# Late routing of two quarters, cached values in another buffer, and expert rows read in pairs of blocks

## The chip, the cores and the metric

The kernel runs on one core of a Trainium2 chip. The time is the device time of one launch, in microseconds (us). The engines are TensorE (PE, with its weight loads as PEld), VectorE (DVE), ScalarE (ACT), GpSimd (POOL) and SyncE (SP). Each runs its own instructions in order; they meet at semaphores. DMAs are issued by SP (hardware queue q1) and by POOL (software queue q0) and run on the same 16 DMA engines.

## The reference, cut to what matters

One layer of an encoder step, in float32, for 256 new tokens of a prompt (two tiles of 128) and 128 tokens of running streams (8 streams x 16, the third tile, "sample"):

```
h = rmsnorm(x);  proj = h @ w_in                     # branch A and B heads, index heads, gates
oA = attention over the top-k keys that an indexer picks   (sample: 128 cached keys a stream)
oB = attention over a band of keys with a learned bias     (sample: 128 cached keys a stream)
x  = x + (sigmoid(gA) * (oA @ w_br_a) + sigmoid(gB) * (oB @ w_br_b)) @ w_out
h2 = rmsnorm(x);  q = h2 @ w_pq                      # 8 heads, two halves of 128
s1, s2 = q1 @ c1.T, q2 @ c2.T                        # 128 keys each
top 16 of s1, top 16 of s2, top 16 of their 256 sums # expert e = 128 * i1 + i2, of 16384
g = softmax(top sums);  a = gelu(u[e] . h2)          # 128 (head, k) slots a token
y = x + sum over slots of g * a * v[e]
```

u and v have 16384 rows of 1024 floats each.

## The kernel before, in words

A first part (to about 185 us) computes tile 0 up to its normalized h2. From there on the program is ordered by **rows**. POOL gathers row n: for slot k of a tile, each of the 128 tokens gets its own row of u (512 KB in all, 4 KB a token) by one indirect DMA into one of six buffers. VectorE multiplies it with h2 and sums it into `dots` (L1606, one instruction of 1.22 us). There are 384 such rows (tiles 0, 1, sample). Then 128 rows of v for the sample are gathered, scaled by the weight and added to x (L1611). Everything else is laid between the rows: each piece of work is a generator that yields a **step** m, and each engine sends it on when it has come to row 4m. So step 64 is row 256, the first of the sample. The plan (`ROUTE`, `DENSE`, `QUERY`, `SAMPLE_AT`) is written by hand, with the same steps on all engines; nothing is reordered when the kernel runs, and an engine that waits holds back all that stands behind it.

**Routing.** `route(t)` on VectorE handles the 8 heads in four quarters of two heads. A quarter has seven pieces, half a step apart (`route_at`): best 8 of the scores, next 8, their sums, next 8 of the sums, places, experts (`routed`), and the softmax sum after an exp of ScalarE (`softmax_exps`). Scores come from TensorE into PSUM and are copied by ScalarE (`queries`, L849) into `sc`. POOL needs quarter q of tile t routed before row 128t + 32q.

**Rows of v for tiles 0 and 1** are not gathered. When a tile's weights are known (`weights`), the expert's two halves and the weight are turned (three transposes at L1232, copies at L875, L876), and a dense array of 128 tokens x 16384 experts is built: `dense[t][i2, token, i1]`. A group of 4 tokens takes four one-hots on VectorE (L1593), four Abs and one Relu on ScalarE (L914, L917), four small matmuls on TensorE (L1244) and a copy by ScalarE into the arena (`put`, L899). 32 groups a tile: tile 0 at steps 44 to 61, tile 1 at steps 65 to 73. At the end TensorE reads all of v once: 128 **blocks** of 128 rows, each 128 x 1024, four matmuls of 512 columns for the two tiles and two halves, 8 instructions a block in the trace (L1261). SP loads a block (512 KB, 4 KB a partition, L570) into one of four places in `ring0`, when the block four before it is used up. The product begins when all 64 groups are put and the sample's four score banks are copied. Rows of the sample's u (from step 73 on) and v go on beside it.

**Memory.** The arena is divided by hand: `raw` (0 to 2047) holds two loads of cached keys, `kcT` (2048 to 4095) them turned, `vc` (4096 to 6143) two loads of cached values. `dense[0]` is arena 0 to 16383, so a group of tile 0 may be put only when its place is free (`ORDER` and the waits in `put`); `dense[1]` is 16384 to 32767 and covers `sc` and the routing space.

**Cached values.** For the sample each pair of heads needs a load of cached keys (k0 to k7) and of values (v0 to v7), in runs of 512 bytes. Load n goes to place n % 2 and waits until load n - 2 is used.

Of the kernel before, what the change touches and what calls it, by code (L numbers as in the profile page):

```python
# [14 lines left out]
P = 128  # L15
# [34 lines left out]
BLOCKS = 128  # L50
VBLOCKS = 4
TOKENS = 4
# [66 lines left out]
def route_at(first, last=3):  # L119
# [3 lines left out]
ROUTE = [[[-7, -7, -5, -5, -3, -3, 0]] + [route_at(2, 4), route_at(6), route_at(13.5)],  # L123
         [route_at(m) for m in (27.5, 31, 34.5, 39.5)],
         [route_at(m) for m in (52.5, 55.5, 58.5, 61.5)]]

# [3 lines left out]

ORDER = [[28, 29, 30, 31] + list(range(8)) + list(range(12, 20)) + list(range(8, 12)) + [20, 21, 27] + list(range(22, 27)),
         list(range(TGROUPS))]
# [12 lines left out]
def build(nc, i, o):  # L145

    with ExitStack() as ctx:  # L147
# [25 lines left out]
        ident = sb("ident", [P, P])  # L173
        ropet = sb("ropet", [P, 2, TILES, HD // 2])
        ropei = sb("ropei", [P, 2, TILES, ID // 2])
        gain = sb("gain", [P, D])
        hgain = sb("hgain", [P, 4, HD])
        igain = sb("igain", [P, ID])
        own = sb("own", [P, P])
# [76 lines left out]
        prob = part(22528, 2048)  # L256
        cand = part(24576, QH * SUMS).rearrange("p (h k) -> p h k", h=QH)
        pick = part(24848, 512).bitcast(BF16).rearrange("p (j k n) -> p j k n", j=PEER_K, k=PEER_K)
        far = part(25360, 32).rearrange("p (h k) -> p h k", h=QH)
        sk = part(25392, 32).bitcast(U32).rearrange("p (h k) -> p h k", h=QH)  # L260
        found1 = part(25424, 64).rearrange("p (n s) -> p n s", s=2)
        qT_sample = chunks(part(25600, 512), PAIRS)
# [16 lines left out]
        rowbuf = rows_ring[:, :].rearrange("p (s c) -> p s c", s=ROWS)  # L279
        vblock = ring0[:, :].rearrange("p (s c) -> p s c", s=VBLOCKS)  # L280

# [149 lines left out]
        def _(sp):  # L431
# [54 lines left out]
            def cache_load(what, n):  # L486

                br, hp = divmod(n, PAIRS)
                src = i[f"cache_{'ab'[br]}_{what}"][0].rearrange("b k h d -> k b (h d)")[:, :, hp * P:hp * P + P]
                if n >= 2:  # L490

                    b2, hp2 = divmod(n - 2, PAIRS)
                    if what == "k":
                        sp.wait_ge(to(C, "transposed"), batch(C, "cache", b2, hp2, 1) + 1)
                    else:
                        sp.wait_ge(to(C, "pv_done"), b2 * PAIRS + hp2 + 1)
                dst = raw if what == "k" else vc
                sp.dma_start(dst[:, n % 2], src).then_inc(S(f"{what}cache_in{n % 2}"), 16)
# [192 lines left out]
        def _(act):  # L691
# [141 lines left out]
            def queries(L):  # L833

                for q in range(4):
                    for k in range(QG):
                        if k % 2 == 0:
                            yield query_at(L.name, q, k // 2, 1)
                        act.wait_ge(to(L, "query_done"), QG * q + k + 1)

                        if q:
                            act.wait_ge(to(L, "score_done"), q)
                        act.activation(L.pqT[:, k, :], L.query_banks[k % 2][:, 0:P], ACT.Copy).then_inc(
                            to(L, "query_copied"), 1)
                    yield query_at(L.name, q, 2, 1)
                    act.wait_ge(to(L, "score_done"), q + 1)
                    if q == 0 and L is not A:
                        act.wait_ge(S("routed"), 4 * L.tile)
                    act.activation(sc[:, QG * q:QG * q + QG, :], chunks(L.score_banks[q % len(L.score_banks)], QG),  # L849
                                   ACT.Copy).then_inc(to(L, "router_copied"), 1)  # L850

            def softmax_exps(t):
# [15 lines left out]
            def dense_weights(t):  # L868
# [9 lines left out]
                def put(g):  # L878
# [4 lines left out]
                    if t == 0 and g == 0:  # L883
                        act.wait_ge(to(B, "score_done"), 4)
                        act.wait_ge(S("state_stored"), 16 * 15)
                    elif t == 0 and first == 0:
                        act.wait_ge(to(C, "pair_scored"), 2 * PAIRS)
                    elif t == 0 and first == 12 * TOKENS:
                        act.wait_ge(to(C, "logits_read"), 2)
                    elif t == 0 and first == 8 * TOKENS:  # L890
# [12 lines left out]
                for g in range(TGROUPS):  # L903
# [15 lines left out]
                    if g:  # L919
# [5 lines left out]
                                         softmax_exps(SAMPLE), gelus(0), dense_weights(0), gelus(1), dense_weights(1),  # L925
                                         gelus(SAMPLE))]
            start_laid(between)
# [6 lines left out]
        def _(pe):  # L934
# [137 lines left out]
            def values(L, br):  # L1072
# [9 lines left out]
                for hp in range(PAIRS):  # L1082
# [5 lines left out]
                    pe.wait_ge(to(L, "transposes_copied"), batch(L, "prob", br, hp) + 1)  # L1088
                    n = br * PAIRS + hp
                    if L is C:  # L1090
                        pe.wait_ge(S(f"vcache_in{n % 2}"), 16 * (n // 2 + 1))
                    for odd in range(2):
# [11 lines left out]
                        for b in range(STREAMS):  # L1104
                            ins = pe.matmul(out[:, b * NEW:b * NEW + NEW], vc[:, n % 2, b, HD * odd:HD * odd + HD],
                                            probT[:, hp % 2, p0 + b * NEW:p0 + b * NEW + NEW], start=False,
# [149 lines left out]
            pe.wait_ge(S("dense_put"), 2 * TGROUPS)  # L1256
            for b in range(BLOCKS):
                pe.wait_ge(S(f"block_in{b % VBLOCKS}"), 16 * (b // VBLOCKS + 1))
                for t in range(SAMPLE):
                    for half in range(2):  # L1260
                        ins = pe.matmul(wide[:, 2 * t + half, :], dense[t][:, :, b],  # L1261
                                        vblock[:, b % VBLOCKS, half * 512:half * 512 + 512],
                                        start=b == 0, stop=b == BLOCKS - 1)
                ins.then_inc(S("block_used"), 1)


        @block.vector
        def _(v):
# [244 lines left out]
            def route(t):  # L1513

                L, scores = LANES[t], sc
                for q in range(4):
                    at = ROUTE[t][q]
                    keyed = [lambda n: scores[:, QG * q + n, :], lambda n: rtop[:, n, :]]
                    paired = [lambda n: cand[:, n, :], lambda n: sv[:, n, :]]
# [53 lines left out]
            def weights(t):  # L1573
# [43 lines left out]
            v.sem_inc(S("y_ready"), 1)  # L1617
            v.wait_ge(S("block_used"), BLOCKS)
            for t in range(SAMPLE):
# [44 lines left out]
```

## Time and profile before

| what | value |
|---|---|
| time, median of 3 runs (lowest to highest) | 1447.33 us (1446.6 to 1452.55) |
| profiled execution: time, span | 1450.86 us, 1449.0 us |
| busy: PE, DVE, POOL, ACT | 1164.9, 992.3, 644.2, 294.4 us |
| matmuls of the v product (L1261) | 1024, 442.1 us |
| rows of u on DVE (L1606) | 384, 459.5 us |
| rows of v on DVE (L1611) | 128, 164.5 us |
| gathers of u, of v: busy on POOL | 470.7 us, 127.7 us |
| one-hots on ACT (L914), DVE (L1593, arena) | 81.0 us, 36.5 us |
| DMA | 460.63 MB, mean 318 GB/s; q0 271.66 MB, q1 188.14 MB |

The profile is of one execution. Busy times of engines run side by side and don't add up to the span. An idle time is put down to what ended it ("<-"). DMA share is the mean busy share of the 16 DMA engines; it can read slightly over 1.

### The profile page before, as it was taken

How to read it: one execution, taken by the hardware profiler on the slowest of the kernel's cores; microseconds unless marked ns; L12 is line 12 of the kernel's file. 1: busy time of each engine (PE TensorE's matmuls, PEld its weight loads, DVE VectorE, ACT ScalarE, POOL GpSimd, SP SyncE). 2: the span in 40 equal slices, each digit the busy share in tenths (PEclk: the TensorE clock that was granted, in tenths of full speed). 3: DMA queues.
4: the chain of work that ended last, by engine and by line, in shares of the span. 5: the costliest groups of instructions: out<-in, count | busy, mean ns of one | idle time of the engine just before them, and what ended most of it. 6: DMA issues, size and time to landing. Idle time of an engine off the chain costs nothing. (4 is left out here: it accounts for less than half of the span.)

```text
span 1449.0 us, 12990 instructions
## 1 busy us (share of the span) xinstructions
PE 1164.9 (80%) x4321; PEld 793.3 (55%) x4321; DVE 992.3 (68%) x2236; ACT 294.4 (20%) x715; POOL 644.2 (44%) x570
## 2 busy tenths in 40 slices
PE   6999898874589877884766662378999999999998
PEld 3444763332256676643445552365666666666665
DVE  3521367897867696886676999998656666666665
ACT  1240210103301121230344343595000000000000
POOL 2100052347445553554454444656445454444452
PEclk9999999987768786895786785567999999999999
DMA  9976497667989969998698667777999999999997
GB/s 334 331 282 231 150 343 269 235 231 266 372 273 348 373 227 336 348 344 334 233 359 278 240 194 244 249 225 249 410 409 409 409 409 410 409 409 409 409 407 318
DMA packets 167059, 460.63 MB, mean 318 GB/s; under 512 B 14880, under 2 KB 36816, under 8 KB 166736
## 3 DMA queue, kind: packets, MB, share of 16 engines
q0 software_dynamic: 74784, 271.66, 50.6%
q1 hardware_dynamic: 92208, 188.14, 35.1%
q8 instruction: 34, 0.56, 0.2%
q14 instruction: 33, 0.27, 0.0%
HBM read 453.41 MB, written 6.34 MB: 317 GB/s over the span
## 5 line engine op out<-in xcount | busy, mean ns | idle before, releaser
L673 POOL DMA_INDIRECT rows_ring<-in_peer_u,expert x384 | 470.7, 1226 | 445.8 <-DVE dots L1606 348.2
L1606 DVE CUSTOM_DVE_ANT_0 rows_ring<-rows_ring,arena 128x1024 f32<-128x1024 f32 x384 | 459.5, 1222 | 132.4 <-DMA rows_ring<-in_peer_u,expert 129.8
L1261 PE MATMUL wide<-ring,arena 128*128 128x512 f32 x1024 | 442.1, 595 | 0.7 <-issue 0.7
L1261 PEld LDWEIGHTS wide<-ring,arena 128*128 128x128 f32 x1024 | 302.5, 296 | 139.9 <-issue 3.9
L1611 DVE SCALAR_TENSOR_TENSOR x<-rows_ring,dots,x 128x1024 f32<-128x1024 f32 x128 | 164.5, 1285 | 97.1 <-DMA rows_ring<-in_peer_v,expert 95.6
L673 POOL DMA_INDIRECT rows_ring<-in_peer_v,expert x128 | 127.7, 997 | 133.5 <-DVE x L1611 129.4
L914 ACT ACTIVATE hot<-iota,turned 128x128 f32<-128x128 f32 x256 | 81.0, 389 | 0.1
L945 PE MATMUL transB<-ident,arena 128*128 128x128 f32 x165 | 32.9, 330 | 29.5 <-ACT arena L706 17.1
L706 ACT ACTIVATE arena<-transB 128x512 f32<-128x512 f32 (+2 forms) x44 | 24.7, 565 | 149.8 <-PE transB L945 146.1
L1244 PE MATMUL accumA<-arena,hot 128*128 128x128 f32 x128 | 25.0, 357 | 35.0 <-ACT hot L917 25.4
L1244 PE MATMUL transA<-arena,hot 128*128 128x128 f32 x128 | 25.8, 365 | 30.6 <-ACT hot L917 23.8
L970 PE MATMUL accumA<-ring,arena 128*128 128x512 f32 (+1 forms) x96 | 43.0, 608 | 9.0 <-ACT arena L727 6.8
L945 PE MATMUL transA<-ident,arena 128*128 128x128 f32 x94 | 20.7, 352 | 34.4 <-DVE arena L1275 8.3
L591 POOL TENSOR_SCALAR ssh<-ssh 128x8 f32<-128x8 f32 (+3 forms) x10 | 5.0, 503 | 97.3 <-DVE ssh L1333 83.0
L1209 PE MATMUL wide<-arena 128*128 128x128 f32 x320 | 42.8, 301 | 0.8 <-ACT arena L706 0.8
L1244 PEld LDWEIGHTS accumA<-arena,hot 128*128 128x128 f32 x128 | 21.6, 255 | 39.3 <-ACT hot L917 27.7
L945 PEld LDWEIGHTS transB<-ident,arena 128*128 128x128 f32 x165 | 22.5, 166 | 37.5 <-ACT arena L706 21.1
L1209 PEld LDWEIGHTS wide<-arena 128*128 128x128 f32 x320 | 42.3, 218 | 1.1 <-issue 1.1
L1244 PEld LDWEIGHTS transA<-arena,hot 128*128 128x128 f32 x128 | 22.2, 261 | 34.4 <-ACT hot L917 26.6
L917 ACT ACTIVATE hot<-hot 128x512 f32<-128x512 f32 x64 | 40.3, 630 | 2.0
L591 POOL TENSOR_SCALAR ssx<-ssx 128x1 f32<-128x1 f32 x6 | 1.8, 297 | 86.3 <-ACT rows_ring L694 72.6
L1593 DVE TENSOR_SCALAR arena<-iota,turned 128x128 f32<-128x128 f32 x128 | 36.5, 356 | 5.2 <-PE accumA L1244 4.3
(273 smaller groups left out, 1568.4 us busy)
## 6 DMA issues: line engine op xcount, KB each, us to landing
ring<-in_peer_v SPq DMA_DIRECT2D x128, 512.0 KB
arena<-in_w_in SPq DMA_DIRECT2D x15, 2048.0 KB, 16.3
ring<-in_w_in SPq DMA_DIRECT2D x9, 2048.0 KB
arena<-in_w_pq SPq DMA_DIRECT2D x7, 2048.0 KB, 10.8
ring<-in_w_pq SPq DMA_DIRECT2D x5, 2048.0 KB
arena<-in_w_out SPq DMA_DIRECT2D x4, 2048.0 KB, 7.9
arena<-in_w_br_a SPq DMA_DIRECT2D x3, 2048.0 KB, 7.6
ring<-in_w_br_b SPq DMA_DIRECT2D x3, 2048.0 KB
```

The costliest lines, as they stand in the source:

```text
L673: pool.indirect_dma_start(rowbuf[:, n % ROWS, :], None, u_rows if n < U_ROWS else v_rows, index).then_inc(S(f"rows{n % ROWS}"), 16)
L706: ins = act.activation(dst, src, ACT.Copy)
L914: act.activation(hot2[:, n % 2, j * P:j * P + P], iota[:, :], ACT.Abs, bias=turned[:, 1, tok:tok + 1]).then_inc(S("apart"), 1)
L917: act.activation(hot2[:, n % 2, :], hot2[:, n % 2, :], ACT.Relu, bias=1.0, scale=-1.0).then_inc(S("hot2_ready"), 1)
L945: ins = pe.transpose(L.trans[n % count][:, m * P:m * P + P], src, ident[:, :])
L970: ins = pe.matmul(accum[u % 2][:, 0:GROUPS[g][2]], L.hT[:, c, :], slot_weights(G.name, name)[:, c, :], start=c == 0, stop=c == DC - 1)
L1209: ins = pe.matmul(L.query_banks[k % 2][:, 0:P], slot_weights(L.name, f"pq{q}")[:, c, k * P:k * P + P], L.h2T[:, c, :], start=c == 0, stop= ...
L1244: ins = pe.matmul(built[(g + 1) % 2][:, j * P:j * P + P], hot2[:, n % 2, j * P:j * P + P], hot1[t][:, n % 2, j * P:j * P + P], start=True, ...
L1261: ins = pe.matmul(wide[:, 2 * t + half, :], dense[t][:, :, b], vblock[:, b % VBLOCKS, half * 512:half * 512 + 512], start=b == 0, stop=b = ...
L1593: ins = v.tensor_scalar(hot1[t][:, n % 2, j * P:j * P + P], iota[:, :], turned[:, 0, tok:tok + 1], turned[:, 2, tok:tok + 1], ALU.is_equal ...
L1606: v.tensor_tensor_reduce(row, row, h2[:, t, :], 1.0, 0.0, ALU.mult, ALU.add, dots[:, t, k:k + 1]).then_inc(S("row_used"), 1)
L1611: v.scalar_tensor_tensor(out=x1[:, SAMPLE, :], in0=row, scalar=dots[:, SAMPLE, k:k + 1], in1=x1[:, SAMPLE, :], op0=ALU.mult, op1=ALU.add). ...
```

## The change

Three things, and what they entail.

- **Order of work.** Tile 1's last quarter is routed from step 42 (39.5 before), the sample's quarters from 53, 57.5, 75, 80 (52.5, 55.5, 58.5, 61.5). The sample's last two score banks stay in PSUM until tile 1's keys are turned, and are copied by `late_scores` into `keys` and into the rope and gain tables (now one tensor, `tables`); the two quarters use `hot2` as routing space, after all 64 groups are built. `dense[1]` may be put when 10 quarters are routed.
- **Cached values.** v6 and v7 go into `raw`, when keys 6 and 7 are turned, and are loaded behind gate1; the groups' order in `dense[0]` changes with it.
- **Pairs of blocks.** A load reads 256 rows of v, 8 KB a partition: partition p gets rows 2p and 2p + 1 of the pair. Two places of 1 MB. Expert e is now in pair e >> 8, partition (e >> 1) & 127, block e & 1 of the pair; the two numbers are computed in `weights(t)` in seven more instructions.

```diff
-ROUTE ...  [route_at(m) for m in (27.5, 31, 34.5, 39.5)],
-           [route_at(m) for m in (52.5, 55.5, 58.5, 61.5)]]
+ROUTE ...  [route_at(m) for m in (27.5, 31, 34.5, 42)],
+           [route_at(m) for m in (53, 57.5, 75, 80)]]
-ORDER = [[28, 29, 30, 31] + list(range(8)) + list(range(12, 20)) + list(range(8, 12)) + [20, 21, 27] + ...
+ORDER = [[28, 29, 30, 31] + list(range(4, 8)) + list(range(12, 20)) + list(range(4)) + list(range(8, 12)) + ...
+        def scores_at(t, q):
+            if t < SAMPLE or q < 2:
+                return sc[:, QG * q:QG * q + QG, :]
+            flat = keys[...].rearrange("p t n s -> p (t n s)") if q == 2 else tables[:, 0:512]
+            return flat.rearrange("p (g k) -> p g k", g=QG)
...
# sync: cache_load
+                    elif n < 6:
+                        sp.wait_ge(to(C, "pv_done"), b2 * PAIRS + hp2 + 1)
                     else:
-                        sp.wait_ge(to(C, "pv_done"), b2 * PAIRS + hp2 + 1)
-                dst = raw if what == "k" else vc
+                        sp.wait_ge(to(C, "transposed"), batch(C, "cache", 1, hp, 1) + 1)
+                dst = raw if what == "k" or n >= 6 else vc
...
             for name in ("gate1", "gate2", "gate3"):
                 weights("sample", name)
+                if name == "gate1":
+                    cache_load("v", 6)
+                    cache_load("v", 7)
             sp.wait_ge(to(C, "gate_done"), 4)
             x_load(SAMPLE)
             for name in ("br_a", "br_b"):
                 weights("sample", name)
-            cache_load("v", 6)
-            cache_load("v", 7)
...
-            for b in range(BLOCKS):
-                if b >= VBLOCKS:
-                    sp.wait_ge(S("block_used"), b - VBLOCKS + 1)
-                sp.dma_start(vblock[:, b % VBLOCKS, :], i["peer_v"][0, b * P:b * P + P, :]).then_inc(
-                    S(f"block_in{b % VBLOCKS}"), 16)
+            for b in range(BLOCKS // 2):
+                if b >= VPAIRS:
+                    sp.wait_ge(S("pair_used"), b - VPAIRS + 1)
+                src = i["peer_v"][0, 2 * b * P:2 * b * P + 2 * P, :].rearrange("(p j) c -> p (j c)", j=2)
+                sp.dma_start(vpair[:, b % VPAIRS, :], src).then_inc(S(f"pair_in{b % VPAIRS}"), 16)
...
# scalar
+            def late_scores():
+                for q in (2, 3):
+                    yield DENSE[1][0]
+                    act.wait_ge(S("turned"), 2)
+                    act.wait_ge(to(C, "score_done"), q + 1)
+                    act.activation(scores_at(SAMPLE, q), chunks(C.score_banks[q % 2], QG), ACT.Copy).then_inc(
+                        to(C, "router_copied"), 1)
...
-                        act.wait_ge(S("routed"), 12)
+                        act.wait_ge(S("routed"), 10)
...
# vector: route(t)
                     yield at[2]
+                    if late:
+                        v.wait_ge(S("built"), 2 * TGROUPS)
...
-                    found = found1[:, :, :] if t == SAMPLE else keys[:, t, part, :]
+                    found = found1[:, :, :]
...
# vector: weights(t), tiles 0 and 1
-                    step(v.tensor_tensor(part, part, gate[:, t, q * w:q * w + w], ALU.mult), "weights_ready")
+                    step(v.tensor_tensor(part, part, gate[:, t, :], ALU.mult))
+                    high, low, e = keys[:, t, :, 0], keys[:, t, :, 1], expert[:, t, :]
+                    bits = gate[:, t, :].bitcast(U32)
+                    step(v.tensor_scalar(bits, e, 1, 127, ALU.logical_shift_right, ALU.bitwise_and))
+                    step(v.tensor_copy(low, bits))
+                    step(v.tensor_scalar(bits, e, 8, None, ALU.logical_shift_right))
+                    step(v.tensor_copy(high, bits))
+                    step(v.tensor_scalar(e, e, 1, None, ALU.bitwise_and))
+                    step(v.tensor_copy(gate[:, t, :], e))
+                    step(v.scalar_tensor_tensor(out=high, in0=high, scalar=2.0, in1=gate[:, t, :], op0=ALU.mult,
+                                                op1=ALU.add), "weights_ready")
```

## Rows read from the trace of the kernel before

**Rows 1.** Chain of waits, in order of time: start us, us, what

```profile
922.74 0.22 DVE dots L1581
...
1001.32 442.10 PE wide L1261 x1024
```

**Rows 2.** Windows of PE: from:to, us, PE busy, PEclk, DMA share, GB/s

```profile
1020.00:1440.00 420.00, 420.00 (x980) 1.00 1.02 406
```

**Rows 3.** Windows, busy of PE, PEld, DVE, ACT, POOL, then clock, DMA share, GB/s

```profile
792.10:913.60 121.50, 57.48 (x360) 53.42 (x360) 118.29 (x420) 49.31 (x130) 57.28 (x44) 0.72 0.68 227
...
924.50:1001.00 76.50, 55.44 (x256) 47.62 (x256) 73.73 (x198) 73.28 (x194) 44.08 (x34) 0.68 0.72 232
```

**Rows 4.** Timeline of VectorE: start us, us, line, ..., [idle before <-releaser]

```profile
695.93 0.19 DVE L1568 TENSOR_REDUCE esum<-sv 128x2 f32<-128x32 f32 x1 [20.40 <-ACT sv L856]
...
703.42 1.22 DVE L1477 TENSOR_TENSOR arena<-wide,arena 128x1024 f32<-128x1024 f32 x1 [4.47 <-PE wide L1122]
```

**Rows 5.** Timeline of TensorE at the sample's second values

```profile
683.93 0.66 PE L1102 MATMUL accumB<-arena 128*64 128x128 f32 x2 [19.86 <-DMA arena<-in_cache_b_v]
```

**Rows 6.** Timeline of SyncE, 600 to 700

```profile
614.74 0.37 SPq L440 DMA_DIRECT2D arena<-in_w_in  x1
...
657.27 13.75 SPq L498 DMA_DIRECT2D arena<-in_cache_b_v  x2
```

**Rows 7.** DMA queues, 669.6 to 677.6: packets, MB, share of 16 engines

```profile
q0 software_dynamic: 643, 2.33, 74.0%
q1 hardware_dynamic: 638, 0.86, 29.7%
```

**Rows 8.** One window, VectorE: all its work, L1606 alone, L1593 alone

```profile
824.95:858.80 33.85, 32.98 (x116) 0.76 0.68 228
...
824.95:858.80 33.85, 14.23 (x24) 0.76 0.68 228
...
824.95:858.80 33.85, 6.69 (x24) 0.76 0.68 228
```

**Rows 9.** Waits of VectorE, 696.6 to 792.2: us in total, times, longest

```profile
DVE rtop L1506 <- ACT arena L849: 8.2, 1, 8.2
DVE rows_ring L1606 <- DMA rows_ring<-in_peer_u,expert: 7.8, 6, 4.5
```

**Rows 10.** The product run's window, VectorE: L1606 alone, L1611 alone

```profile
1001.30:1443.40 442.10, 107.20 (x176) 0.99 1.01 401
...
1001.30:1443.40 442.10, 164.45 (x128) 0.99 1.01 401
```

**Rows 11.** Timeline of VectorE, the last rows of v

```profile
1436.21 5.46 DVE L1611 SCALAR_TENSOR_TENSOR x<-rows_ring,dots,x 128x1024 f32<-128x1024 f32 x4 [1.28 <-DMA rows_ring<-in_peer_v,expert]
```

**Rows 12.** Instructions of lines L849 and L1581: ns min/median/max

```profile
L849 ACT ACTIVATE arena<-wide x8: 597/597/597, 169.0 to 873.5; 128x512 f32<-128x512 f32 x8
...
L1581 DVE TENSOR_TENSOR dots<-dots,gate x6: 185/188/291, 596.4 to 1191.8; 128x32 f32<-128x32 f32 x4, 128x128 f32<-128x128 f32 x2
```

**Rows 13.** Timeline of SyncE in the product run

```profile
1007.41 0.33 SPq L570 DMA_DIRECT2D ring<-in_peer_v  x1
...
1010.84 17.49 SPq L570 DMA_DIRECT2D ring<-in_peer_v  x6
...
1100.11 27.80 SPq L570 DMA_DIRECT2D ring<-in_peer_v  x9
```

**Rows 14.** DMA queue of SyncE, 1009.1 to 1013.5

```profile
q1 hardware_dynamic: 143, 0.52, 31.8%
```

**Rows 15.** DMA queue of SyncE, 1014.3 to 1017.6

```profile
q1 hardware_dynamic: 141, 0.52, 39.9%
```

**Rows 16.** DMA queues, 1093.3 to 1095.8

```profile
q1 hardware_dynamic: 133, 0.52, 51.7%
q0 software_dynamic: 140, 0.51, 51.4%
```

**Rows 17.** Page, part 2: DMA packets of the whole execution by size

```profile
DMA packets 167059, 460.63 MB, mean 318 GB/s; under 512 B 14880, under 2 KB 36816, under 8 KB 166736
```

More of the change, by code:

```diff
@@ L50 @@
 BLOCKS = 128
-VBLOCKS = 4
+VPAIRS = 2
 TOKENS = 4
@@ L123 @@
 ROUTE = [[[-7, -7, -5, -5, -3, -3, 0]] + [route_at(2, 4), route_at(6), route_at(13.5)],
-         [route_at(m) for m in (27.5, 31, 34.5, 39.5)],
-         [route_at(m) for m in (52.5, 55.5, 58.5, 61.5)]]
+         [route_at(m) for m in (27.5, 31, 34.5, 42)],
+         [route_at(m) for m in (53, 57.5, 75, 80)]]
 DENSE = [(35, 44, 1.8), (64.5, 65, 4)]
-ORDER = [[28, 29, 30, 31] + list(range(8)) + list(range(12, 20)) + list(range(8, 12)) + [20, 21, 27] + list(range(22, 27)),
+ORDER = [[28, 29, 30, 31] + list(range(4, 8)) + list(range(12, 20)) + list(range(4)) + list(range(8, 12)) + [20, 21, 27] + list(range(22, 27)),
          list(range(TGROUPS))]
@@ L173, in build @@
         ident = sb("ident", [P, P])
-        ropet = sb("ropet", [P, 2, TILES, HD // 2])
-        ropei = sb("ropei", [P, 2, TILES, ID // 2])
+        tables = sb("tables", [P, 576])
+        ropet = tables[:, 0:192].rearrange("p (a t d) -> p a t d", a=2, t=TILES)
+        ropei = tables[:, 192:288].rearrange("p (a t d) -> p a t d", a=2, t=TILES)
+        hgain = tables[:, 288:544].rearrange("p (n d) -> p n d", n=4)
+        igain = tables[:, 544:576]
         gain = sb("gain", [P, D])
-        hgain = sb("hgain", [P, 4, HD])
-        igain = sb("igain", [P, ID])
         own = sb("own", [P, P])
@@ L256, in build, with routing_space @@
         prob = part(22528, 2048)
[L257 to L261, printed above, removed]
+        def routing_space(ap):
+            return (ap[:, 0:272].rearrange("p (h k) -> p h k", h=QH),
+                    ap[:, 272:784].bitcast(BF16).rearrange("p (j k n) -> p j k n", j=PEER_K, k=PEER_K),
+                    ap[:, 784:816].rearrange("p (h k) -> p h k", h=QH),
+                    ap[:, 816:848].bitcast(U32).rearrange("p (h k) -> p h k", h=QH),
+                    ap[:, 848:912].rearrange("p (n s) -> p n s", s=2))
+        space = routing_space(part(24576, 912))
+        late_space = routing_space(hot2[:, :, :].rearrange("p s c -> p (s c)"))
+        def scores_at(t, q):
+            if t < SAMPLE or q < 2:
+                return sc[:, QG * q:QG * q + QG, :]
+            flat = keys[:, :, :, :].rearrange("p t n s -> p (t n s)") if q == 2 else tables[:, 0:512]
+            return flat.rearrange("p (g k) -> p g k", g=QG)
         qT_sample = chunks(part(25600, 512), PAIRS)
@@ L845, in queries @@
                     yield query_at(L.name, q, 2, 1)
+                    if L is C and q >= 2:
+                        continue
                     act.wait_ge(to(L, "score_done"), q + 1)
@@ L848, in queries @@
                         act.wait_ge(S("routed"), 4 * L.tile)
[L849 removed]
+                    act.activation(scores_at(L.tile, q), chunks(L.score_banks[q % len(L.score_banks)], QG),
                                    ACT.Copy).then_inc(to(L, "router_copied"), 1)
+            def late_scores():
[5 more added lines that the diff above has]
+                        to(C, "router_copied"), 1)
             def softmax_exps(t):
@@ L885, in put @@
                         act.wait_ge(S("state_stored"), 16 * 15)
-                    elif t == 0 and first == 0:
+                    elif t == 0 and first == 4 * TOKENS:
                         act.wait_ge(to(C, "pair_scored"), 2 * PAIRS)
@@ L889, in put @@
                         act.wait_ge(to(C, "logits_read"), 2)
-                    elif t == 0 and first == 8 * TOKENS:
+                    elif t == 0 and first == 0:
                         act.wait_ge(to(C, "pv_done"), 2 * PAIRS)
@@ L1089, in values @@
                     n = br * PAIRS + hp
+                    cached = vc if n < 6 else raw
                     if L is C:
@@ L1104, in values @@
                         for b in range(STREAMS):
-                            ins = pe.matmul(out[:, b * NEW:b * NEW + NEW], vc[:, n % 2, b, HD * odd:HD * odd + HD],
+                            ins = pe.matmul(out[:, b * NEW:b * NEW + NEW], cached[:, n % 2, b, HD * odd:HD * odd + HD],
                                             probT[:, hp % 2, p0 + b * NEW:p0 + b * NEW + NEW], start=False,
@@ L1256, in _ @@
             pe.wait_ge(S("dense_put"), 2 * TGROUPS)
[L1257 to L1264, printed above, removed]
+            for b in range(BLOCKS // 2):
+                pe.wait_ge(S(f"pair_in{b % VPAIRS}"), 16 * (b // VPAIRS + 1))
+                for n in range(2 * b, 2 * b + 2):
+                    for t in range(SAMPLE):
+                        for half in range(2):
+                            c0 = n % 2 * D + half * 512
+                            ins = pe.matmul(wide[:, 2 * t + half, :], dense[t][:, :, n],
+                                            vpair[:, b % VPAIRS, c0:c0 + 512], start=n == 0, stop=n == BLOCKS - 1)
+                ins.then_inc(S("pair_used"), 1)
         @block.vector
@@ L1513, in route @@
             def route(t):
-                L, scores = LANES[t], sc
+                L = LANES[t]
                 for q in range(4):
                     at = ROUTE[t][q]
-                    keyed = [lambda n: scores[:, QG * q + n, :], lambda n: rtop[:, n, :]]
+                    late = t == SAMPLE and q >= 2
+                    scores = scores_at(t, q)
+                    cand, pick, far, sk, found1 = late_space if late else space
+                    keyed = [lambda n: scores[:, n, :], lambda n: rtop[:, n, :]]
                     paired = [lambda n: cand[:, n, :], lambda n: sv[:, n, :]]
@@ L1580, in weights @@
                     part = dots[:, t, q * w:q * w + w]
-                    step(v.tensor_tensor(part, part, gate[:, t, q * w:q * w + w], ALU.mult), "weights_ready")
+                    if t == SAMPLE:
+                        step(v.tensor_tensor(part, part, gate[:, t, q * w:q * w + w], ALU.mult), "weights_ready")
+                        continue
+                    step(v.tensor_tensor(part, part, gate[:, t, :], ALU.mult))
[9 more added lines that the diff above has]
+                                                op1=ALU.add), "weights_ready")
             def dense_weights(t):
```

6 lines of the change are left out of this document (3 added, 3 removed).

## The prediction

> **What bounds the kernel now.** I read the chain of waits first. Its last piece is one unbroken run of TensorE's 1024 product matmuls, 442.1 us from 1001.3 [rows 1]; between 1020 and 1440 TensorE is busy all the time [rows 2]. So the end is the start of that run + 442 + 5.6 us (last additions and stores, to the span's end at 1449.0). The run starts when tile 1's dense weights are built, 924.5 to 1001, with ScalarE busy for 73.3 of 76.5 us [rows 3]; that waits for VectorE to finish tile 1's rows and weights, at 922.7 [rows 1]. Before it, from 792.1 to 913.6, VectorE is busy for 118.3 of 121.5 us [rows 3]: there a microsecond of VectorE is a microsecond of the end. Further back VectorE isn't full, it stands still: 20.4 us for an exp of ScalarE, then 4.5 us for a branch product [rows 4]. ScalarE is late because TensorE stood for 19.86 us for one cached value load [rows 5], which SyncE issued at 657.3 (the next at 670.7) [rows 6]. The last phase needs one more view, the DMA: it is full there, 406 GB/s at a share of 1.02 [rows 2].
>
> **Part 1, cached values 6 and 7 loaded earlier, into the free key buffers.** The load now waits for the transposes of keys 6 and 7 (steps 32.5 and 34), not for the values' own buffer, and is there long before step 40: TensorE's 19.9 us go. On SyncE's queue load 7 now stands ahead of gate2's weights, issued at 614.7 [rows 6]: its wait holds them some 2 us, and its 1024 small packets go first. I take 2 us of delay for the gate products (bounds: 0, if the gate weights have slack, and 12, the time of 1024 such packets at the 638 in 8 us of [rows 7]). Sample x and the branch weights keep their place. VectorE then takes up branch product a at 703.4 - 17.9 = 685.5, since ScalarE is no longer caught either: **-17.9 us**.
>
> **Part 2, tile 1's last quarter from step 39.5 to 42.** A quarter costs the window of one less its rows and one-hots [rows 8]: 33.85 - 14.23 - 6.69 = 12.9 us. Five of its seven pieces, 8 us, now come behind step 43, on VectorE's path; taken out in front they bring nothing, for VectorE waits there. They cover some 2 of the 7.8 us that it later waits for gathered rows [rows 9]: **+6**.
>
> **Part 3, the sample's first two quarters a little later.** VectorE waits 8.2 us for ScalarE's copy of the first scores [rows 9]. Half a step later, two rows and a one-hot group (2 x 1.19 + 1.12 = 3.5 us by [rows 8]) fill part of it: **-3.5**. The second quarter moves within the full stretch: 0.
>
> **Part 4, the sample's last two quarters behind step 75.** They leave the full stretch: 2 x 12.9 = -25.8. What is late next there? A row with its share of one-hots then takes VectorE (2 x 1.19 + 0.9 x 1.12)/2 = 1.7 us, and 524,288 B in 1.7 us are 308 GB/s, where the DMA brought 227 [rows 3] and can bring 406; ScalarE was busy for 49 and TensorE for 57 of 121.5 us. Two 2 MB weight loads pass as well, so I give back 2.5 us for late gathers: **-23.3**. The quarters come back at steps 75 to 83, in the product run, where VectorE is busy with rows for 107 + 164 of 442 us [rows 10]: 216 rows, one in 2.04 us. 12 rows hide 12 x 0.8 = 10 of a quarter's 12.9; 3 us a quarter delay the rows, which end at 1441.7 [rows 11], 1.7 before TensorE: about 2 us at the end if nothing else changes. The new wait for all 64 groups (step 76) lies 3 steps behind the last one-hot; behind it stand VectorE's rows and through them POOL's gathers, with six buffers in hand. Score copies 2 and 3 wait until the keys are turned; behind them on ScalarE stands only the building.
>
> **Part 5, added at the turn of tile 1.** Seven chained VectorE operations split the expert's number behind the last product, on the chain of [rows 1]. No row has this kind at this size. Below: the 128x32 form of that product, 0.19 us; above: its 128x128 form, 0.29, and 0.04 between steps [rows 12]: 1.3 to 2.3, I take 1.8, as the size is 128x128 but most rows of that line lie low. Two 128x512 copies of ScalarE, 0.6 each [rows 12], now stand ahead of its first one-hot: 1.2. Tile 0's seven come at step 34, ahead of waits that cover them. **+3.0.** The packed constant tables are the same DMAs; in the new order of groups the wait for the values (done near step 41) meets group 17 at step 53. Without that cover ScalarE would stand.
>
> The run so starts at -17.9 + 6 - 3.5 - 23.3 + 3.0 = **-36** us, near 965.
>
> **Part 6, pairs, two in flight.** TensorE's work is the same: blocks are asked for every (27.80 - 0.33)/8 = 3.43 us [rows 13], a pair is 6.87. But a buffer is asked for again only when its pair is used, and needed 6.87 us later; a block had 10.3 us. What does a load take beside the gathers? SyncE issues at 1007.4 and 1010.8 [rows 13]. The first's packets (143 with completions) lie in 1009.1 to 1013.5 [rows 14], the second's 141 in 1014.3 to 1017.6 [rows 15]: 3.5 us ahead, 3.3 of transfer, 6.8 for 512 KB. Later 128 packets of v pass beside 140 of the gathers in 2.5 us [rows 16]: the queues share packet by packet, and they do so with unequal sizes (638 of mostly 512 B against 643 [rows 7]). A pair has 128 packets, if its rows of 8 KB stay whole; the page's 323 packets of 8 KB and over [rows 17] leave room for the 128 bias rows of 8,224 B and the 128 of 12,288 B, so I take that. Then 1.05 MB + 0.52 MB of gathers at 409 GB/s take 3.85 us; with 3.5 ahead and 0.4 for completion and wake-up 7.75, 0.9 more than there is. With two buffers the wait falls on every second pair: 6.87 + 7.75 = 14.6 us for two. It lasts while rows are gathered: 216 x 0.524 MB at the 265 GB/s that two pairs in 14.6 us (144 GB/s) leave, 427 us, 29 double pairs x 0.9 = 26; I take **+25**, as the first pairs are there. Ends: 0, if the start is as short as the first block's 1.7 us (5.9 in all), and +57, if the queues share by bytes: 3.5 + 5.1 + 0.4 = 9.0, 2.1 us each, 27 times.
>
> The Trainium skill speaks for the pairs (DMA: Bandwidth & Descriptors, "Anatomy of one DMA"): for GpSimd's path it fits 2.0 us plus bytes over 436 GB/s, and "Rules for kernel authors" asks for 1 MiB or more per DMA. An estimate by that fit is 3.2 us for a block and 4.4 for a pair, hidden in 6.87, and the sum would have no stall. For a block beside gathers the trace does not agree: 6.8 us.
>
> **Sum.** -36 + 25 = -11 us on the profiled 1450.86, which is 3.5 above the median of 1447.33: forecast **1436**.
>
> **Rivals.**
> (a) *Pairs come in time.* For it: the first block started after 1.7 us, and TensorE never waits today. Against: the second took 6.8 us for half the bytes. -36 + 2 (rows late) = -34: 1413.
> (b) *The other side: late pairs eat more than all the rest gives.* The place is the product run, the price (load - 6.87) for each of some 28 double pairs; it decides from 6.87 + 36/28 = 8.15 us a load, above which the kernel is slower. At 9.0: +57, net +21: 1468. For it: a semaphore needs the slowest of 16 engines, and one load of twice the bytes has not been seen beside gathers. Against: the equal packet counts.
> (c) *VectorE's freed time isn't passed on.* It meets the next wait (branch or output weights, gathers at half the bandwidth), or the full stretch becomes bound by gathers. If half of parts 1 to 4 comes, the start gains 18 and stalls take 18 to 25: 1447 to 1454. For it: 7.8 us of waits for gathers already [rows 9]. Against: 227 GB/s in the full stretch.
> That loads, order or steps would not change as the diff says has no chance.
>
> **Chances.** A measurement of this kernel tells 0.5%, 7.2 us. The forecast's case 0.45 (own range 1425 to 1448): 0.37 faster, 0.08 same. (a) 0.18, faster. (c) 0.18: 0.13 same, 0.05 slower. (b) 0.19: 0.01 same, 0.18 slower. Faster 0.55, same 0.22, slower 0.23. The range takes in (a) and most of (b): 1408 to 1464.
>
> **What would show it.** Right: no wait of TensorE for cache_b_v, none of 20 us at VectorE's sum of exps; a product run that starts at 960 to 970 and lasts 460 to 475 us, with waits of about 0.9 us for v loads at every second pair, which stop when the rows end, well before TensorE. Wrong: a run of 442 (a), of over 490 (b), a start after 980 (c). If ScalarE's building takes over 79 us from the turn, part 5 was mis-sized.

## The result and the profile after

| | time, median (lowest to highest) | span | product run of TensorE |
|---|---|---|---|
| before | 1449.94 us (1446.6 to 1452.74) | 1449.0 | 1001.3 to 1443.4, 442.1 |
| after | 1466.83 us (1463.88 to 1467.93) | 1466.1 | 969.8 to 1460.5, 490.7 |
| forecast | 1436 (range 1408 to 1464) | | near 965, 460 to 475 |

The ratio is 1.0114, 95% interval 1.0082 to 1.0146: slower by 1.1%, where faster by some 0.8% (11 us) was forecast, and outside the range. The median before stands at 1449.94 us here, with one run more than the 1447.33 that the forecast started from. The product run starts 31.5 us earlier (36 were forecast) and takes 48.6 us longer (25 were forecast).

The page of the kernel after:

```profile
span 1466.1 us, 12943 instructions
PE 1171.2 (80%) x4321; PEld 783.7 (53%) x4321; DVE 994.2 (68%) x2250; ACT 298.9 (20%) x719; POOL 700.9 (48%) x570
...
GB/s 336 343 279 218 137 360 269 248 188 289 369 285 345 359 232 351 294 363 372 334 332 254 243 299 269 228 275 397 390 414 411 410 403 413 414 413 412 316 163 137
...
PE 43%; DMA 23%; DVE 17%; ACT 10%; POOL 4%; issue 2%; SPq 0%; DVEq 0%; ACTq 0%; POOLq 0%
...
L1296 PE MATMUL wide<-ring,arena 128*128 128x512 f32 x1024 | 460.2, 607 | 31.2 <-DMA ring<-in_peer_v 30.5
L1296 PEld LDWEIGHTS wide<-ring,arena 128*128 128x128 f32 x1024 | 299.5, 297 | 191.6 <-DMA ring<-in_peer_v 60.5
...
L1674 DVE TENSOR_TENSOR x<-wide,x 128x1024 f32<-128x1024 f32 x2 | 2.4, 1220 | 76.7 <-PE wide L1296 76.7
...
ring<-in_peer_v SPq DMA_DIRECT2D x64, 1024.0 KB, 7.9
```

The first row of L1296 answers to [rows 1, 2]: the product matmuls, which nothing held up before, now wait 30.5 us for v, and their weight loads wait 60.5. A pair's load takes 7.9 us to landing. The GB/s drop from 412 to 137 in the last slices, and VectorE waits 76.7 us before the last additions: the gathered rows, which ended 1.7 us before TensorE [rows 11], now end long before it. Two windows of the product run, until the last row and behind it (columns as in [rows 3]), say the same:

```profile
970.00:1383.00 413.00, 382.50 (x844) 246.55 (x845) 294.68 (x443) 5.98 (x9) 273.01 (x211) 0.99 1.01 402
1383.00:1460.00 77.00, 77.00 (x181) 52.67 (x179) 0.83 (x1) 0.00 (x0) 0.00 (x0) 1.00 0.41 143
```

While rows are gathered, TensorE is idle for 30.5 of 413 us, at a DMA share of 1.01; behind them it is busy all the time and 143 GB/s are enough. The chain of waits shows the pattern (start us, us, what):

```profile
1150.72 7.89 DMA ring<-in_peer_v
1158.65 7.25 PE wide L1296 x16
1165.92 9.49 DMA ring<-in_peer_v
...
1214.62 8.05 DMA ring<-in_peer_v
1222.72 7.25 PE wide L1296 x16
1229.99 9.25 DMA ring<-in_peer_v
...
1369.82 7.88 DMA ring<-in_peer_v
1377.74 82.79 PE wide L1296 x192
```

One cycle is a load, then its pair's 16 matmuls, then the next load into the place that they free. The other place's pair is used inside that load and never appears; it waits too at times, 7 times for 3.2 us in all, against 26 waits and 27.2 us before the chain's pairs. From 1150.72 to 1369.82 there are 14 such cycles, 15.65 us each, for two pairs that need 2 x 6.87 = 13.74. From the run's start to 1377.74 TensorE takes 408.0 us for 52 pairs, 50.7 more than 52 x 6.87. The last 192 matmuls (12 pairs) follow without a wait.

### The profile page after: what moved, and what is told of

The parts are those of the page before. It is cut to its first block, busy times and chain, and to the rows that moved or that the text cites. A ratio compares the mean times of both kernels' runs of the same rounds, so it can differ in the third digit from the quotient of the medians.

```text
span 1466.1 us, 12943 instructions
## 1 busy us (share of the span) xinstructions
PE 1171.2 (80%) x4321; PEld 783.7 (53%) x4321; DVE 994.2 (68%) x2250; ACT 298.9 (20%) x719; POOL 700.9 (48%) x570
## 2 busy tenths in 40 slices
DMA packets 157842, 460.62 MB, mean 314 GB/s; under 512 B 13856, under 2 KB 35792, under 8 KB 149328
## 3 DMA queue, kind: packets, MB, share of 16 engines
q1 hardware_dynamic: 82992, 188.14, 34.5%
## 4 chain that ended last, share of the span: by engine, by line
PE 43%; DMA 23%; DVE 17%; ACT 10%; POOL 4%; issue 2%; SPq 0%; DVEq 0%; ACTq 0%; POOLq 0%
PE wide L1296 19%; DMA ring<-in_peer_v 14%; DVE rows_ring L1660 6%; DMA rows_ring<-in_peer_u,expert 5%; ACT hot L946 4%; PE wide L1242 2%; POOL rows_ring L694 2%; PE accumB L1023 2%; DMA arena<-in_w_in 2%; ACT hot L949 2%; PE wide L1097 2%; PE accumB L1002 2%; PE accumA L1242 1%; PE wide L1063 1%; ACT arena L931 1%
## 5 line engine op out<-in xcount | busy, mean ns | idle before, releaser
L694 POOL DMA_INDIRECT rows_ring<-in_peer_u,expert x384 | 489.4, 1274 | 389.5 <-DVE dots L1660 278.5
L1296 PE MATMUL wide<-ring,arena 128*128 128x512 f32 x1024 | 460.2, 607 | 31.2 <-DMA ring<-in_peer_v 30.5
L1296 PEld LDWEIGHTS wide<-ring,arena 128*128 128x128 f32 x1024 | 299.5, 297 | 191.6 <-DMA ring<-in_peer_v 60.5
L694 POOL DMA_INDIRECT rows_ring<-in_peer_v,expert x128 | 166.8, 1303 | 74.9 <-DVE x L1665 50.0
L1674 DVE TENSOR_TENSOR x<-wide,x 128x1024 f32<-128x1024 f32 x2 | 2.4, 1220 | 76.7 <-PE wide L1296 76.7
L1277 PE MATMUL accumA<-arena,hot 128*128 128x128 f32 x128 | 23.3, 339 | 30.5 <-ACT hot L949 17.0
L977 PEld LDWEIGHTS transA<-ident,arena 128*128 128x128 f32 x94 | 13.6, 181 | 51.3 <-issue 11.8
```

The source lines that it names most:

```text
L694: pool.indirect_dma_start(rowbuf[:, n % ROWS, :], None, u_rows if n < U_ROWS else v_rows, index).then_inc(S(f"rows{n % ROWS}"), 16)
L977: ins = pe.transpose(L.trans[n % count][:, m * P:m * P + P], src, ident[:, :])
L1277: ins = pe.matmul(built[(g + 1) % 2][:, j * P:j * P + P], hot2[:, n % 2, j * P:j * P + P], hot1[t][:, n % 2, j * P:j * P + P], start=True, ...
L1296: ins = pe.matmul(wide[:, 2 * t + half, :], dense[t][:, :, n], vpair[:, b % VPAIRS, c0:c0 + 512], start=n == 0, stop=n == BLOCKS - 1)
```

## The experiments

Before's median was 1452.58 us beside the first four experiments, 1452.01 beside the next four and 1448.91 beside the last.

**Which part costs, which part gives.** e1 keeps the pair numbering and its seven instructions, but loads each pair as two halves of 512 KB into four places. e2 is the change without pairs: blocks, numbering and loads as before. e3 keeps the two places of 1 MB and fills each by two DMAs of 4 KB rows. e4 is the kernel before with the pairs alone.

```diff
# e1, from after (e2 besides has block n = rows 128 n on, and no seven instructions)
-            for b in range(BLOCKS // 2):
-                if b >= VPAIRS:
-                    sp.wait_ge(S("pair_used"), b - VPAIRS + 1)
-                sp.dma_start(vpair[:, b % VPAIRS, :], src).then_inc(S(f"pair_in{b % VPAIRS}"), 16)
+            for n in range(BLOCKS):
+                if n >= 4:
+                    sp.wait_ge(S("block_used"), n - 3)
+                src = ...rearrange("(p j) c -> p j c", j=2)[:, n % 2, :]
+                sp.dma_start(vblock[:, n % 4, :], src).then_inc(S(f"block_in{n % 4}"), 16)
# e3, from after
+                for j in range(2):
+                    sp.dma_start(vpair[:, b % VPAIRS, j * D:j * D + D], src[:, j, :])...
```

> The changed kernel with its numbering of experts kept, but each pair loaded as two halves (row 2p, then row 2p + 1; 512 KB, 4 KB a partition) into four places that are each freed after their own eight matmul instructions. Theory A (two places leave a load only 6.87 us, and beside the gathers it takes some 8.4 us from release to the next matmul): the waits go, the product run is 442 to 444 us as before the change, the time about 1418 us. Rival B (the pairwise rows or their numbering cost time themselves, by strided reads or slower loads): the run stays above 460 us, 1440 us or more. Rival C (the run is longer because two quarters of routing now lie in it): it stays near 490 us, about 1466 us.

Measured: 1420.41 us (1419.44 to 1421.35), ratio 0.9793 (0.9753 to 0.9832). Its matmuls, its loads, and the end on VectorE's timeline:

```profile
L1295 PE MATMUL wide<-ring,arena 128*128 128x512 f32 x1024 | 439.8, 593 | 0.7 <-issue 0.7
...
ring<-in_peer_v SPq DMA_DIRECT2D x128, 512.0 KB, 6.8
```
```profile
1402.27 9.62 DVE L1665 SCALAR_TENSOR_TENSOR x<-rows_ring,dots,x 128x1024 f32<-128x1024 f32 x7 [1.28 <-DMA rows_ring<-in_peer_v,expert]
1412.04 2.36 DVE L1674 TENSOR_TENSOR x<-wide,x 128x1024 f32<-128x1024 f32 x2
```

The whole stall is gone with the pair loads, and the numbering costs the run nothing. The end passes to the rows: TensorE ends at 1409.3, the last additions start at 1412.0, 2.7 us later.

> The change without its third part: late routing and the cached values' new place stay, blocks and the seven splitting operations are as before the change. Theory A: run of 442 us, which starts 1 to 2 us earlier than the changed kernel's 969.8, so 1415 to 1418 us, and faster than the kernel before by 31 to 34 us. Rival C (the late quarters in the run cost): above 1440 us. Against e1 it prices the seven operations: 1.8 us by the prediction, nothing if they are hidden.

Measured: 1414.94 us (1410.76 to 1416.24), ratio 0.9746 (0.9703 to 0.9789), the best of all and faster than both kernels. Its chain:

```profile
966.25 441.34 PE wide L1293 x1024
1407.59 0.02 issue
1407.61 1.23 DVE x L1657
```

One unbroken run again, as in [rows 1], 35.1 us earlier. Between e2 and after lies the pairs' price: 52 us of time, 49 of it in the run, the rest in its later start (969.8 against 966.25). e1 has the seven instructions too and starts at 969.5, 3.3 us behind e2, where 1.8 was expected for them.

> The changed kernel with each pair still released and awaited as a whole (two places of 1 MB), but loaded by two DMAs of 4 KB rows, 256 packets for 128. Theory A with sharing packet by packet: a pair then needs 1.05 MB beside 1.05 MB of gathers, 5.1 us for 3.85, so two pairs take 1.3 us longer than the 15.5 us of the changed kernel, rows end sooner, and the run is about 510 us: 1487 us. If the queues share by bytes: no difference, 1467 us. If 8 KB packets are slow in themselves: faster than 1460 us.

Measured: 1503.37 us (1499.83 to 1512.16), ratio 1.0382 (1.0329 to 1.0436).

```profile
L1298 PE MATMUL wide<-ring,arena 128*128 128x512 f32 x1024 | 464.0, 611 | 58.9 <-DMA ring<-in_peer_v 58.1
```

The same bytes in twice the packets give the run 31 us more (522 against 491), where about 510 us was expected. That fits queues that share the engines packet by packet: with 256 packets of 4 KB a pair needs twice as many turns as with 128 of 8 KB. It isn't all of the 31 us: the second DMA is issued 0.33 us behind the first, and this stands in each cycle of e3's chain, which takes 16.7 us at 1197.86 for the 15.65 of after. So the pairs' packets of 8 KB did help; it is the two places that hurt.

> The kernel before with the third part alone: pairs, two in flight, and the seven operations. Theory A: the run starts 2 us later than before (about 1003) and takes 490 us instead of 442: about 1500 us. Rival C (routing in the run is part of the 49 us): less than 1485 us.

Measured: 1498.33 us (1496.35 to 1502.29), ratio 1.0323 (1.0281 to 1.0365). The matmuls of e4, and the last lines of its chain:

```profile
L1263 PE MATMUL wide<-ring,arena 128*128 128x512 f32 x1024 | 456.7, 604 | 33.4 <-DMA ring<-in_peer_v 32.7
```
```profile
1397.20 7.25 PE wide L1263 x16
1404.47 7.58 DMA ring<-in_peer_v
1412.10 82.79 PE wide L1263 x192
```

The run takes 489.4 us, starting at 1005.5 (+4.2, with the seven instructions, and 1.8 us more of waiting for the cached value). So the longer run comes with the pairs, whatever stands before them. 1412.10 - 1005.47 = 406.6 us for the 52 pairs, 408.0 in after.

**The early parts one by one.** e5 has the late routing alone, e6 the cached values' place alone.

```diff
# e6, from before
-                    else:
+                    elif n < 6:
                         sp.wait_ge(to(C, "pv_done"), b2 * PAIRS + hp2 + 1)
+                    else:
+                        sp.wait_ge(to(C, "transposed"), batch(C, "cache", 1, hp, 1) + 1)
-                dst = raw if what == "k" else vc
+                dst = raw if what == "k" or n >= 6 else vc
# and cache_load("v", 6), cache_load("v", 7) behind gate1; groups' order with it
```

> e2 without the cached values' new place: only the late routing steps and the later score copies are left of the change; v6 and v7 wait again for the values' own buffer. By the prediction's parts: the stall of some 20 us of TensorE returns, and with tile 1's last quarter now at step 42 it hits VectorE at the branch product instead of at the softmax sum. Theory A (part 1 is worth its 18 us less the 6 of part 2 and what fills waits): the product run starts at 980 to 986, 1430 us. Rival D (all of the gain comes from the late quarters; the cached load was hidden by work that VectorE had left): 1415 to 1420 us.

Measured: 1436.01 us (1433.51 to 1438.38), ratio 0.9885 (0.9857 to 0.9914); the run starts at 988.2 (-13.1), 2 us behind the 980 to 986 expected, and takes 442.1. TensorE waits 22.9 us for the cached value again, and VectorE now has its wait at the branch product:

```profile
710.81 1.22 DVE L1506 TENSOR_TENSOR arena<-wide,arena 128x1024 f32<-128x1024 f32 x1 [21.67 <-issue]
```

> The kernel before with the second part alone: v6 and v7 into the key buffers behind gate1's weights, and the order of groups that goes with it; the routing steps are as before. Theory A: VectorE's 20.4 us before the exp go, the product run starts 14 to 18 us earlier than 1001, 1432 to 1436 us. Rival D: the freed time is lost again at the next waits (scores' copy, gathers): less than 8 us, 1442 us or more.

Measured: 1428.60 us (1424.99 to 1431.75), ratio 0.9834 (0.9804 to 0.9864); the run starts at 977.2 (-24.1, where 14 to 18 was expected) and takes 439.8. VectorE's waits for gathered rows and for the score copy, 640 to 800 us (us in total, times, longest):

```profile
DVE rows_ring L1610 <- DMA rows_ring<-in_peer_u,expert: 10.5, 12, 4.6
DVE rtop L1510 <- ACT arena L852: 5.0, 1, 5.0
```

The second was 8.2 us [rows 9]: the earlier values give 3.2 us here, which neither theory had.

**How many places.** e7 is e2 with three places of 512 KB instead of four: a lead of 6.87 us for a load that takes 6.8. e8 is after with three row buffers instead of six, so fewer gathers stand in the queue. e9 is after with a third place for a pair, made from row buffers.

```diff
# e7, from e2: n >= 3, wait for n - 2, place n % 3
# e8, from after
-ROWS = 6
+ROWS = 3
# e9, from after
-ROWS = 6
+ROWS = 4
-VPAIRS = 2
+VPAIRS = 3
+        vpair = [ring0[:, 0:2048], ring0[:, 2048:4096], rows_ring[:, 4096:6144]]
```

> e2 with three places for blocks of 512 KB instead of four. Theory A, written as a rule: n places give n loads in the longer of n times 3.43 us and 3.43 us plus the time from release to the next matmul, some 7.2 us here (6.2 to the last packet, 1.0 to the matmul). For three places 10.6 us against 10.3: the run is 10 to 20 us longer than 441, with jitter, and the time 1425 to 1435 us. Rival E (only the size of the transfer counts, one load of 1 MB at a time): a run of 442 us, 1415 us.

Measured: 1441.97 us (1438.27 to 1445.41), ratio 0.9926 (0.9895 to 0.9957); run 466.6, which is 25 more than in e2 and over the 10 to 20 expected.

```profile
L1293 PE MATMUL wide<-ring,arena 128*128 128x512 f32 x1024 | 456.9, 605 | 10.4 <-DMA ring<-in_peer_v 9.4
```

A lead equal to the load's duration is too little, and what it costs is hardly seen as idle: 9.4 us of waits before matmuls for a run 25 us longer. The rest is time in which matmuls run, 456.9 us against 441.3 in e2: those behind a late weight load last longer (605 ns on the mean of all against 594).

> The changed kernel with three row buffers instead of six, so that at most three gathers stand ahead of a pair's load. Theory F (the 3 us before a load's first packet are the gathers that stand in the DMA engines' queues): in the product run a pair lands in 6 to 7 us instead of 7.9, TensorE waits less, the run is 450 to 475 us instead of 491, and rows end later in it. Rival G (the delay is SyncE's or the queue's own under load): 7.9 us stay, the run is 485 us or more. The start of the run may be later, because rows come slower with three buffers.

Measured, in a single run: 1670.92 us; the rows are far too slow with three buffers, and the product run starts at 1076.1. It takes 487 us, not 450 to 475:

```profile
L1296 PE MATMUL wide<-ring,arena 128*128 128x512 f32 x1024 | 462.2, 609 | 25.5 <-DMA ring<-in_peer_v 24.3
```

The first packet of a load comes earlier (about 1.8 us behind the issue on the mean, 3.0 in after), but its packets then take longer, and the median load is 7.4 us against 7.9. So a shorter queue of gathers does little for the stall (a run of 487 us against 490.7). That is a miss, and says little more, since with the row rate so much else changed.

> The changed kernel with a third place for a pair of v blocks, made of half of the row buffers: four row buffers of 4 KB stand where eight did, so that a pair's load goes out two pairs of products (13.7 us) ahead instead of one (6.87 us). Theory: the loss is the short lead alone, since a pair takes 8.3 to 8.5 us from the end of its predecessor's products to its own first matmul; 13.7 is far above that, so nothing of the products waits for v, the run of 1024 matmuls takes 440 to 448 us instead of 490.7, and the time is 1414 to 1428, as with single blocks in four places. Rival 1: loads of 1 MB beside the gathers of rows cost TensorE something by themselves (8 KB packets hold the DMA engines longer), and the run stays over 455. Rival 2: four row buffers feed the row additions too slowly, they end after the products, and the kernel ends with VectorE at 1435 or later although no product waits for v.

(After has six row buffers; the eight of this text is a slip.) Measured: 1521.07 us (1513.6 to 1527.62), ratio 1.0518 (1.0491 to 1.0545). The matmuls by the tile that they read, the window of the run (TensorE's, VectorE's and the others' busy time as above), and the end of VectorE's timeline:

```profile
L1296 PE MATMUL wide<-ring,arena 128*128 128x512 f32 x688 | 299.0, 592 | 0.7 <-issue 0.7
...
L1296 PE MATMUL wide<-rows_ring,arena 128*128 128x512 f32 x336 | 147.6, 592 | 0.0
...
ring<-in_peer_v SPq DMA_DIRECT2D x43, 1024.0 KB, 8.2
```
```profile
1000.30:1440.50 440.20, 439.81 (x1024) 302.27 (x1024) 254.51 (x410) 6.22 (x9) 222.31 (x183) 1.00 0.96 364
```
```profile
1504.75 1.28 DVE L1665 SCALAR_TENSOR_TENSOR x<-rows_ring,dots,x 128x1024 f32<-128x1024 f32 x1 [0.35 <-DMA rows_ring<-in_peer_v,expert]
```

The loads of 1 MB are no faster (8.2 us), yet TensorE waits for none: the run is 440.2 us. The traffic beside the loads is somewhat lighter here (364 GB/s in the run, 402 in after's stretch with rows), but a load of 8.2 us would still be late in two places, where it has 6.87. So the cause is the lead, and not the size of a load or of its packets; rival 1 is out. Rival 2 came true with it: with four row buffers the rows lag so far that the run starts at 1000.3 and VectorE adds rows until 1506, 65 us behind TensorE's last matmul. The kernel is slower than all but e8, for another reason than after is. I expected 1414 to 1428 and misjudged what two row buffers are worth.

## Why the prediction was wrong

**What bounds the kernel: right.** The end stayed the product run's start and length plus some 5.6 us: 969.8 + 490.7 + 5.6 = 1466.1.

**Part 1, cached values: right in kind, too small.** There is no wait for cache_b_v in after, and the sum of exps that stood for 20.40 us [rows 4] follows its predecessor at once:

```profile
601.80 0.19 DVE L1607 TENSOR_REDUCE esum<-sv 128x2 f32<-128x32 f32 x1 [6.35 <-ACT sv L888]
...
709.32 0.18 DVE L1607 TENSOR_REDUCE esum<-sv 128x2 f32<-128x32 f32 x1
```

The first row is an earlier such sum, which waited 2.74 us before, and 2.7 again in e1 and e2; its 6.35 is not the change's. Alone the part gives -24.1 us at the run's start (e6) against -17.9: the branch product starts at 683.5, not the 685.5 that allowed 2 us for late gate products, the score copy's wait shrinks by 3.2, and 1 us stays open.

**Parts 2 to 4, late routing: right in kind, too large.** I had +6 - 3.5 - 23.3 = -20.8. Alone they give -13.1 (e5), and beside the cached values -35.1 + 24.1 = -11.0 (e2 less e6), which includes the two score copies. With the copies' 1.2 my sum is -19.6. Part 3 is not what failed: the wait for the score copy, 8.2 us before and 5.0 in e6, is gone in e5, e2 and after, more than the 3.5 counted. Other waits grew. From 600 to 890 us, VectorE's for gathered rows are 10.5 us in e6; in e2 (us in total, times, longest):

```profile
DVE rows_ring L1643 <- DMA rows_ring<-in_peer_u,expert: 20.1, 15, 5.1
DVE arena L1630 <- PE transA L1276: 6.7, 3, 5.1
DVE arena L1630 <- PE accumA L1276: 5.8, 4, 2.6
```

Part 4 gave back 2.5 us for late gathers; in e2 they take 9.6 more than in e6. The last two rows are one-hots that wait for TensorE's small matmuls, 12.5 us against 4.6 in e6: no part had this term. How the two divide between parts 2 and 4 the runs do not separate. That the start came out near is partly luck, for the errors of part 1 and of parts 2 to 4 nearly cancel: the last product before the building starts at 888.3, 34.5 us earlier than in [rows 1], where I had 39.

**Part 5: right.** The seven instructions on VectorE's timeline, first and last:

```profile
888.27 0.30 DVE L1623 TENSOR_TENSOR dots<-dots,gate 128x128 f32<-128x128 f32 x1
888.61 0.23 DVE L1628 TENSOR_SCALAR gate<-expert 128x128 uint32<-128x128 uint32 x1
...
890.53 0.29 DVE L1634 SCALAR_TENSOR_TENSOR keys<-keys,gate 128x128 f32<-128x128 f32 x1
```

The following transpose starts at 890.93, 2.66 us behind the product's start, where it was 0.31 before: 2.35 us against the 1.8 taken; the two score copies take 1.0, against 1.2. From the product to the run it is 81.5 us, 78.6 before: +2.9, forecast +3.0.

**Part 6, the pairs: the step that failed.** Its mechanism was right: a pair has 128 packets of 8 KB (the page after counts 157842 packets against the 167059 of [rows 17]), the queues share packet by packet (e3), the wait falls mostly on every second pair, and it stops when the rows end. Its size was wrong: "with 3.5 ahead and 0.4 for completion and wake-up 7.75", and "6.87 + 7.75 = 14.6 us for two". A cycle takes 15.65, and on the mean of the whole stretch with rows two pairs lose 1.95 us and not 0.9, and the term of +25 came out as 48.6. Three windows between the issue at 1214.62 and the matmul at 1222.72 show where a load's time goes (queue: packets, MB, share of 16 engines):

```profile
q0 software_dynamic: 388, 1.40, 103.3%
...
q1 hardware_dynamic: 144, 1.05, 64.0%
q0 software_dynamic: 164, 0.60, 37.8%
...
q0 software_dynamic: 69, 0.27, 102.8%
```

From 1214.7 to 1218.1 only the gathers' 388 packets pass; from 1218.1 to 1222.05 all 144 of the load (16 of them its completions) beside 164 of the gathers; from 1222.05 to 1222.7 the gathers alone again. So 3.5 us ahead and 3.9 of transfer, as forecast, and then 0.65 us before the matmul, where I had 0.4 for all of it. Some loads of the chain are longer (9.49, 9.25): the mean of the 14 cycles' loads is 8.21 us, 0.46 above my 7.75. An error as large is on the other side of the release. I gave the pair's own work 6.87 us, its period in a full run, but after a wait TensorE needs 7.25 from the first matmul to the release (7.37 on the mean of the cycles; one shows 8.95), 0.50 more. With 0.06 us between release and issue and between landing and matmul this is 7.37 + 8.21 + 0.06 = 15.64. Over all 26 cycles, the longer first ones with them, it is 1.95 us each above 13.74, which make the 50.7; I had 29 of 0.9.

**The rivals.** (b) came true, with its threshold and nearly its price. It decided from "8.15 us a load"; counted as I counted, from where a pair's work should end to the next matmul, a load took 15.64 - 6.87 = 8.77 us. It gave +57, where 51 was measured. What I held for the reason, sharing by bytes, did not happen: it came from the spread of the loads, the time between last packet and matmul, and the 0.50 us of TensorE's own. So that its price was near is luck. (a) is refuted by the waits, (c) by the start at 969.8. My range stopped at 1464 though I had worked out 1468: it should have held the other side's own number.

**Larger loads.** At 512 KB in four places the run is 439.8 to 441.3 us, at 1 MB in two 489.4 to 490.7, at 1 MB in three 440.2: the size did not decide. The Trainium skill (DMA: Bandwidth & Descriptors, "Rules for kernel authors") asks for DMAs of 1 MiB or more; these runs show no gain from it in the run of the products. A load of 1 MB lands in 7.9 us beside the gathers and in 4.7 once they have ended (the one issued at 1439.94, whose 144 packets pass from 1440.85 to 1444.3 with nothing beside them). The Trainium skill's fit for one DMA of GpSimd's path (same page, "Anatomy of one DMA"; an estimate of 4.4 us for 1 MB) is near the second alone, though these loads are SyncE's.

## What to carry to other kernels

As these runs show it, doubling a transfer in the same memory halves the number in flight and doubles the work that each slot's loop must hide: with n slots the engine needs max(n x D, D' + R) for n loads, where D is the work on one in a full run, D' that work when it starts behind a wait, and R all from its release to the first matmul on the next data. Here R was 8.3 us for 1 MB and about 7.2 for 512 KB (e7: three blocks in 11.0 us while rows are gathered, less 3.8), so two pairs (7.4 + 8.3 against 13.7) and three blocks (3.8 + 7.2 against 10.3) wait; three pairs (15.7 against 20.6) and four blocks (11.0 against 13.7) don't. Both R come from the cases that wait; the two that don't wait are the test. Take R from a load that runs beside the busiest traffic of that stretch, leave room for what varies (after's loads on the chain took 7.1 to 9.5 us beside the gathers), and price memory taken from another ring, for here two of six row buffers were worth more than the whole gain: e9 is 106 us slower than e2.

## What the runs showed of the hardware

- A load issued while another queue saturates the DMA engines mostly waits some 3 to 3.5 us for its first packet (0.9 in after once the gathers have ended), and can then get nearly every second one whatever its size: 144 with 1.05 MB beside 164 with 0.60 in one load of after, where 133 with 0.52 MB passed beside 140 with 0.51 before [rows 16]. With 4 KB packets the same pairs in the same places took 31 us more over the run (e3, part of it the second issue).
- Waiting for data costs TensorE more than its idle time before matmuls shows: 31.2 us idle for a run 48.6 longer (after), 10.4 for 25 (e7). The rest is in matmul time, 460.2 us against 441.3 in e2: the first matmul of the pair at 1222.72 lasts 0.80 us instead of 0.59. The wait of the late weight load before it is in the weight loads' own row (60.5 us in all for v).
- From the last packet of a load to the matmul it was 0.65 us (after, the load issued at 1214.62).
